# Transposing all rows of a decoder layer's first phase on TensorE, with one load for identity and gain

### What is the reference?

```python
def rmsnorm(x, g):
    xf = x.astype(jnp.float32)
    y = xf * lax.rsqrt(jnp.mean(xf * xf, axis=-1, keepdims=True) + RMS_EPS)
    return (y * g.astype(jnp.float32)).astype(x.dtype)
...
        hn = rmsnorm(h, norm_mix_g)
        z = hn @ w_in + b_in
        za, zg, zu, zv = jnp.split(
            z, [CONV_WIDTH, 2 * CONV_WIDTH, 2 * CONV_WIDTH + GM_WIDTH], axis=-1)
        conv_out = conformer_conv_group(za, zg, conv_w, conv_b, conv_ln_g, conv_ln_b)
        gm_out = gmlp_group(zu, zv, gm_ln_g, gm_ln_b, gm_w_s, gm_b_s)
        h = h + jnp.concatenate([conv_out, gm_out], axis=-1) @ w_out
        h = h + cross_attention(rmsnorm(h, norm_xa_g), mn, xa_wq, xa_wkv, xa_wo)
        h = h + swiglu(rmsnorm(h, norm_ffn_g), ffn_w_gate_up, ffn_w_down)
    return rmsnorm(h, final_norm_g)
```

### Which lines change?

The norm gain is no longer loaded replicated on 128 partitions: one load brings the identity and the gain as 8 rows of 128, VectorE splits the gain into three bf16 parts, TensorE spreads them over the partitions with row selectors, and VectorE copies the sum out. All 16 blocks are transposed by TensorE; ahead of blocks 1 to 3 stand 24, 30 and 36 matmuls of the identity whose result is not used. Rows 4 to 7 are loaded behind the second and third quarter of the GLU weights. Statistics of blocks 0 and 1 are finished one by one, rows 2 and 3 are scaled ahead of the copies of blocks 1 and 2, and the mask of the position weights is loaded once and not eight times. Toeplitz groups 0 and 2 are spread by ScalarE, 1 and 3 by VectorE. `windows` is split in two, so that GpSimd's queue issues its first part ahead of another load.

```diff
+def first_windows(eng, k, g):
     b, n = k.r1.find("halo")
...
+def last_windows(eng, k, g):
...
+    sp.dma_start(out=k.idg[:], in_=k.idg_d).then_inc(k.ld_idg, 16)
     rows(0)
     rows(1)
-    sp.dma_start(out=k.gb1[:], in_=k.g_mix_d.partition_broadcast(128)).then_inc(k.ld_gb1, 16)
     rows(2)
     rows(3)
     sp.dma_start(out=k.vec[:], in_=k.vec_d).then_inc(k.ld_vec, 16)
+
+    sp.wait_ge(k.ld_win["q1"], 16)
     rows(4)
     rows(5)
-
-    sp.wait_ge(k.ld_win["q1"], 16)
+    sp.wait_ge(k.ld_win["q2"], 16)
     rows(6)
     rows(7)
-
-    for g in range(8, NSUB):
-        sp.wait_ge(k.hs.sem, k.hs.count(0, g))
-        sp.dma_start_transpose(out=k.hnT1[:, :, g * 128:(g + 1) * 128], in_=rows1(k, g)[:]).then_inc(k.tr_x[g - 8], 16)
-
-    windows(sp, k, 0)
+    first_windows(sp, k, 0)
+    last_windows(sp, k, 0)
...
 # GpSimd's queue
-    for i in range(4):
-        pool.wait_ge(k.tr_x[i], 16)
-    pool.dma_start(out=k.w_uv[:, 4:8, :], in_=w_in_v[:, 4:8, 1024:2048]).then_inc(k.ld_win["uv1"], 16)
-
-    pool.wait_ge(k.tbd.sem, k.tbd.count(0, 3))
-    pool.dma_start(out=k.tc[:, 0], in_=k.tz_d[:, 2]).then_inc(k.ld_tz[1], 16)
-
     pool.wait_ge(k.rstd.sem, k.rstd.count("halo"))
...
+    for g in range(8, 12):
+        b, n = k.r1.find("A1", g)
+        pool.wait_ge(b.full, n + 1)
+    pool.dma_start(out=k.w_uv[:, 4:8, :], in_=w_in_v[:, 4:8, 1024:2048]).then_inc(k.ld_win["uv1"], 16)
...
+    pool.wait_ge(k.tbda.sem, k.tbda.count(0, 3))
+    pool.dma_start(out=k.tc[:, 0], in_=k.tz_d[:, 2]).then_inc(k.ld_tz[1], 16)
+    for g in range(12, NSUB):
+        b, n = k.r1.find("A1", g)
+        pool.wait_ge(b.full, n + 1)
+    pool.dma_start(out=k.w_uv[:, 0:4, :], in_=w_in_v[:, 0:4, 1024:2048]).then_inc(k.ld_win["uv0"], 16)
+    first_windows(pool, k, 1)
     pool.wait_ge(k.tbd.sem, k.tbd.count(1, 3))
     pool.dma_start(out=k.tc[:, 1], in_=k.tz_d[:, 3]).then_inc(k.ld_tz[2], 16)
-    windows(pool, k, 1)
+    last_windows(pool, k, 1)
...
 # TensorE
-    def A1(t, s):
+    def A1(t, s, idle=0):
         g = 4 * t + s
+        b, n = k.r1.take("A1", g)
+        if n:
+            pe.wait_ge(b.out, n)
+
+        for _ in range(idle):
+            pe.matmul(b.f32(128), lhsT=k.identb[:], rhs=k.identb[:], start=True, stop=True)
         pe.wait_ge(k.hs.sem, k.hs.count(0, g))
...
+    for hf in range(2):
+        b, n = k.r1.take("gain", hf)
+        for j in range(4):
+            sel = k.identb[0:8, 4 * hf + j:4 * hf + j + 1].broadcast_to([8, 128])
+            for m in range(3):
+                i = pe.matmul(b.t[:, j * 128:(j + 1) * 128], lhsT=sel, rhs=k.g8b[m][0:8, :], start=(m == 0), stop=(m == 2))
+        i.then_inc(b.full, 1)
     for s in range(4):
-        A1(0, s)
+        A1(0, s, (0, 24, 30, 36)[s])
...
             glu_value(t, c)
             if t == 0:
                 A1(1, 3)
+            if t in (1, 2) and c in (1, 2):
+                A1(t + 1, 2 * c - 2)
+                A1(t + 1, 2 * c - 1)
...
 # ScalarE
+    def spread(ch, q):
...
+        i = act.activation(out=k.tbd_t[ch][32 * q:32 * q + 32, :, :, t0:t0 + 32], in_=k.tc[32 * q:32 * q + 32, 0, :, :, :],
+                           func=AF.Copy)
...
     square1(0)
+    finish(0, 0, 1)
     square1(1)
-    finish(0, 0, 2)
+    finish(0, 1, 2)
...
+            if t == 2:
+                if c == 0:
+                    act.wait_ge(k.ld_tz[0], 16)
+                    act.wait_ge(k.zero.sem, k.zero.count(0))
+                for q in ((0,), (1, 2), (3,), ())[c]:
+                    spread(0, q)
+            else:
+                if c == 0:
+                    act.wait_ge(k.ld_tz[1], 16)
+                    act.wait_ge(k.zero.sem, k.zero.count(2))
+                spread(2, c)
...
 # VectorE
+    dve.wait_ge(k.ld_idg, 16)
+    i = dve.tensor_copy(out=k.identb[:], in_=k.idg[:, 0:128])
...
+    for hf in range(2):
+        b = full(k.r1, "gain", hf)
+        i = dve.tensor_copy(out=k.gb1[:, hf * 512:(hf + 1) * 512], in_=b.f32())
+        i.then_inc(b.out, 1)
...
     transposed1(0)
+    scaled1(2)
     transposed1(1)
-    scaled1(2)
+    scaled1(3)
     transposed1(2)
-    scaled1(3)
     transposed1(3)
...
+            if t in (1, 2) and c >= 2:
+                transposed1(4 * t + 2 * c)
+                transposed1(4 * t + 2 * c + 1)
             glu(t, c)
-            if t == 1 and c == 3:
-                dve.wait_ge(k.ld_tz[0], 16)
-                dve.wait_ge(k.zero.sem, k.zero.count(0))
-                expand(0)
...
             if t == 3 and c == 0:
-                dve.wait_ge(k.ld_tz[1], 16)
-                dve.wait_ge(k.zero.sem, k.zero.count(2))
-                expand(2)
+
+                dve.wait_ge(k.ld_tz[0], 16)
+                dve.wait_ge(k.zero.sem, k.zero.count(1))
+                expand(1)
```

More of the change, by code:

```diff
@@ L140, in declare @@
     k.wd_d = din("ffn_w_down", [HID, D])
-    k.g_mix_d = din("norm_mix_g", [D])
     k.g_xa_d = din("norm_xa_g", [D])
@@ L149, in declare @@
     k.wst_d = din("wst", [128, 8, 128])
-    k.mask_d = din("maskT", [128, 8, 128])
+    k.mask_d = din("maskT", [128, 128])
     k.bs_d = din("bs_rep", [128, 4, 128])
-    k.ident_d = din("ident", [128, 128])
+    k.idg_d = din("identity_and_gain", [128, 256])
     k.out_d = nc.dram_tensor("out", [TOK, D], F32, kind="ExternalOutput").ap()
@@ L157, in load @@
         return nc.alloc_semaphore("ld_" + name)
-    k.ld_ident, k.ld_vec, k.ld_gb1, k.ld_bs, k.ld_bv = (load(n) for n in ("ident", "vec", "gb1", "bs", "bv"))
+    k.ld_idg = load("identity_and_gain")
+    k.ld_vec, k.ld_bs, k.ld_bv = (load(n) for n in ("vec", "bs", "bv"))
     k.ld_x = [load("x%d" % g) for g in range(NSUB)]
@@ L178, in declare @@
     k.tr_P = [nc.alloc_semaphore("tr_P%d" % i) for i in range(2)]
-    k.tr_x = [nc.alloc_semaphore("tr_x%d" % i) for i in range(8)]
     def flag(name):
@@ L186, in declare @@
     k.zero, k.tbd = flag("toeplitz_zeroed"), flag("toeplitz_spread")
+    k.gsplit = flag("gain_split")
+    k.idb, k.one = flag("identity"), flag("a_one")
+    k.tbda = flag("third_toeplitz_spread")
     k.stat, k.lnr, k.rstd = flag("sum_of_squares"), flag("log_mean_square"), flag("rstd_ready")
@@ L245, in declare @@
     k.wst_f = tile("wst_f", R4 + 20 * KB, [128, 8, 128], F32)
-    k.mask_f = tile("mask_f", R4 + 24 * KB, [128, 8, 128], F32)
+    k.mask_f = tile("mask_f", R4 + 24 * KB, [128, 128], F32)
     k.hsh = tile("hsh", R4 + 28 * KB, [128, D], BF16)
@@ L258, in declare @@
     k.a_t = [tile("a%d" % i, R6 + 12 * KB + KB * i, [128, 512], BF16) for i in range(2)]
+    k.idg = tile("idg", R6 + 14 * KB + 512, [128, 256], F32)
+    k.g8r = [tile("g8r%d" % i, R6 + 12 * KB + 512 * (i + 1), [128, 128], F32) for i in range(2)]
+    k.g8b = [tile("g8b%d" % i, R6 + 13 * KB + 512 + 256 * i, [128, 128], BF16) for i in range(2)]
+    k.g8b.append(tile("g8b2", R6 + 10 * KB, [128, 128], BF16))
     k.hnTh = tile("hnTh", R6 + 14 * KB, [128, 8, 32], BF16)
@@ L318, in declare, with block_before, own_block @@
     return k
[L321 to L330, removed]
+def block_before(eng, k, g, c, n, lo, hi, sem):
+    eng.dma_start(out=k.win[c // 2][0:64, c % 2:c % 2 + n, g, lo:hi, :],
+                  in_=k.aTT[64 * g:64 * g + 64, c:c + n, lo:hi, :]).then_inc(sem, 16)
+def own_block(eng, k, g, c, n, lo, hi, sem):
+    eng.dma_start(out=k.win[c // 2][64:128, c % 2:c % 2 + n, g, lo:hi, :],
+                  in_=k.aTT[64 * g:64 * g + 64, c:c + n, lo + 1:hi + 1, :]).then_inc(sem, 16)
+def first_windows(eng, k, g):
     b, n = k.r1.find("halo")
@@ L337, in windows @@
     eng.wait_ge(k.aT.sem, k.aT.count(NT1 - 2, 1))
-    own_block(0, 2, 0, last, k.ld_win01[g])
+    own_block(eng, k, g, 0, 2, 0, last, k.ld_win01[g])
     eng.wait_ge(k.aT.sem, k.aT.count("halo"))
-    block_before(0, 2, 0, last + 1, k.ld_win01[g])
+    block_before(eng, k, g, 0, 2, 0, last + 1, k.ld_win01[g])
+def last_windows(eng, k, g):
+    last = 16 * (NT1 - 1)
     for c in range(2):
         eng.wait_ge(k.aT.sem, k.aT.count(NT1 - 1, c))
-        block_before(c, 1, last + 1, 64, k.ld_win2[c][g])
-        own_block(c, 1, last, 64, k.ld_win2[c][g])
+        block_before(eng, k, g, c, 1, last + 1, 64, k.ld_win2[c][g])
+        own_block(eng, k, g, c, 1, last, 64, k.ld_win2[c][g])
     b, n = k.r1.find("glu", NT1 - 1, "a", 3)
@@ L349, in windows @@
         eng.wait_ge(k.aT.sem, k.aT.count(NT1 - 1, c))
-        block_before(c, 1, 0, 64, k.ld_win2[c][g])
-        own_block(c, 1, 0, 64, k.ld_win2[c][g])
+        block_before(eng, k, g, c, 1, 0, 64, k.ld_win2[c][g])
+        own_block(eng, k, g, c, 1, 0, 64, k.ld_win2[c][g])
 def sync_program(sp, k):
@@ L474, in pool_program @@
     w_in_v = k.w_in_d.rearrange("(k p) n -> p k n", p=128)
-    pool.dma_start(out=k.identb[:], in_=k.ident_d).then_inc(k.ld_ident, 16)
     def rows(g):
@@ L495, in pool_program @@
     pool.memset(k.ones_b[:], 1.0).then_inc(k.ones.sem, k.ones.hit())
-    for i in range(4):
-        pool.wait_ge(k.tr_x[i], 16)
```

(104 more changed lines are left out.)

### What does the profiler show before the change?

The page is one execution under the profiler, slowest core; times in us unless marked ns, Lnnn a source line. Parts: engine busy times, 40 slices in busy tenths (PEclk is TensorE's granted clock), DMA queues, the critical chain, the costliest instruction groups (busy, mean ns, idle before and its releaser), DMA issues.

```text
span 858.8 us, 12508 instructions; the slowest of 8 cores (844.9 to 858.8 us)
## 1 busy us (share of the span) xinstructions
PE 801.3 (93%) x4119; PEld 383.5 (45%) x4192; DVE 440.6 (51%) x675; ACT 292.7 (34%) x575; POOL 86.7 (10%) x100
## 2 busy tenths in 40 slices
PE   1869889999999979999999999999999999999996
PEld 1424464444466434444444444444444444444443
DVE  2487476788746746676633323333233333325447
ACT  3482166567863534443111111111111111134444
POOL 6004232462000010000100001000010000000000
PEclk9998879999999989999999999999999999999999
DMA  9999933009792797454790008500085000002114
GB/s 193 287 214 156 211 62 66 1 2 194 135 168 44 130 158 126 79 111 78 116 162 1 1 1 122 99 1 1 1 123 99 1 0 1 1 1 98 50 73 172
DMA packets 86303, 75.98 MB, mean 88 GB/s; under 512 B 60928, under 2 KB 69376, under 8 KB 86112
## 3 DMA queue, kind: packets, MB, share of 16 engines
q0 software_dynamic: 21440, 42.11, 28.1%
q1 hardware_dynamic: 64800, 33.06, 17.9%
HBM read 82.01 MB, written 8.39 MB: 105 GB/s over the span
## 4 chain that ended last, share of the span: by engine, by line
PE 83%; DMA 8%; issue 3%; DVE 3%; ACT 2%; SPq 1%; POOL 1%; DVEq 0%; ACTq 0%; POOLq 0%
PE psA L601 40%; PE psB L601 39%; DMA sb_w_glu<-w_in 2%; DMA sb_hnT<-sb_hs 2%; DMA sb_h<-x 1%; DMA sb_win<-sb_aTT 1%; SPq L375 1%; PE psA L837 1%; PE psB L837 1%; ACT sb_junk L959 1%; PE psA L734 0%; PE psB L734 0%; PE psA L864 0%; DVE sb_ytmp L1421 0%; PE psB L864 0%
## 5 line engine op out<-in xcount | busy, mean ns | idle before, releaser
L1504 DVE TENSOR_TENSOR sb_h<-psB,sb_h 128x512 f32<-128x512 f32 x111 | 75.8, 690 | 63.9 <-PE psB L601 63.9
L959 ACT ACTIVATE sb_junk<-sb_h 128x1024 bf16<-128x1024 f32 x63 | 66.5, 1055 | 73.1 <-DVE sb_h L1504 53.6
L1637 DVE TENSOR_TENSOR sb_hmid<-psA,sb_sg 128x512 bf16<-128x512 f32 x45 | 31.1, 691 | 116.0 <-PE psA L601 106.3
L1207 ACT ACTIVATE sb_sg<-psB 128x512 f32<-128x512 f32 x44 | 26.3, 597 | 174.0 <-PE psB L601 168.8
L601 PE MATMUL psB<-sb_wd,sb_hmid 128*128 128x512 bf16 x353 | 85.0, 379 | 0.3
L601 PE MATMUL psA<-sb_hnT,sb_wu 128*128 128x512 bf16 x354 | 84.4, 379 | 0.4
L1207 ACT ACTIVATE sb_sg<-psA 128x512 f32<-128x512 f32 x44 | 26.2, 597 | 170.3 <-PE psA L601 170.3
L601 PE MATMUL psA<-sb_hnT,sb_wg 128*128 128x512 bf16 x346 | 82.3, 379 | 1.5 <-DMA sb_hnT<-sb_hs 1.1
L601 PE MATMUL psA<-sb_wd,sb_hmid 128*128 128x512 bf16 x339 | 82.3, 379 | 1.4 <-DVE sb_hmid L1637 1.1
L1637 DVE TENSOR_TENSOR sb_hmid<-psB,sb_sg 128x512 bf16<-128x512 f32 x43 | 29.7, 691 | 104.4 <-PE psB L601 101.2
L601 PE MATMUL psB<-sb_hnT,sb_wg 128*128 128x512 bf16 x344 | 82.4, 379 | 0.4
(11 more groups left out here) (192 smaller groups left out, 945.1 us busy)
## 6 DMA issues: line engine op xcount, KB each, us to landing
out<-sb_yb SPq DMA_DIRECT2D x15, 512.0 KB, 2.6
sb_h<-x SPq DMA_DIRECT2D x8, 512.0 KB, 12.8
sb_h<-x POOLq DMA_DIRECT2D x8, 512.0 KB, 37.1
sb_wg<-ffn_w_gate_up POOLq DMA_DIRECT2D x2, 1536.0 KB, 14.4
sb_wu<-ffn_w_gate_up POOLq DMA_DIRECT2D x2, 1536.0 KB, 22.1
sb_wd<-ffn_w_down POOLq DMA_DIRECT2D x2, 1536.0 KB, 28.7
sb_w_glu<-w_in POOLq DMA_DIRECT2D x4, 512.0 KB, 23.1
sb_w_uv<-w_in POOLq DMA_DIRECT2D x2, 1024.0 KB, 10.5
```

Of the source, the lines that this page charges most:

```text
L959: i = act.activation(out=junk[:], in_=k.h[:, g, :], func=AF.Square, accum_out=k.stat_t[:, si, g:g + 1])
L1207: act.activation(out=k.sgb[m % 2][:], in_=b.f32(), func=AF.Silu).then_inc(b.out, 1)
L1504: i = dve.tensor_tensor(out=k.h[:, g, hf * 512:(hf + 1) * 512], in0=b.f32(), in1=k.h[:, g, hf * 512:(hf + 1) * 512], op=ALU.add)
L1637: dve.tensor_tensor(out=k.hmid[i % 2][:, c, :], in0=b.f32(), in1=k.sgb[m % 2][:], op=ALU.mult).then_inc(b.out, 1)
```

### How fast was the old version?

| what | value |
|---|---|
| time, median of 3 runs | 872.62 us (856.83 to 930.05) |
| profiled execution, its own time | 859.84 us |
| its span, slowest core | 858.8 us (cores 844.9 to 858.8) |
| TensorE busy | 801.3 us, 93% of the span |
| VectorE / ScalarE / GpSimd busy | 440.6 / 292.7 / 86.7 us |
| chain that ended last | PE 83%, DMA 8%, issue 3%, DVE 3%, ACT 2% |

### What was predicted before the run?

Loads, a DMA transpose wait and the convolution's windows were taken to bound TensorE in the first phase; 2.5 + 6.0 - 4.9 + 1.5 + 4.2 + 3 = 12.3 us, less 2 us, gave 848 us, range 836 to 865.

### Faster or slower?

The kernel now needs 2.1% more time.

The changed kernel took 879.54 us in the median of 7 runs (867.08 to 890.33), beside 872.62 us of before; the ratio is 1.021, 95% interval [1.016, 1.026]. In three of the four executions behind that ratio two or four cores ran at a mean granted clock of 0.953 to 0.957, for reasons that no run here explains, so the text compares only cores at 0.975 or more; in executions without such slow cores, on another chip, the ratio was 1.013 [1.009, 1.017]. The profiled execution took 867.08 us, span 866.0 us (cores 858.5 to 866.0, clocks 0.976 to 0.987).

A forecast was written before the change was run, and what follows sets the result against it.

The forecast's parts named there:

- reserve: Over the whole sum of 12.3 us: 2 us, by estimate, will be given back, leaving 10 us off 857 to 860.
- The start: Load ahead of the first GLU matmul at 24.95 us: dropping the gain's 512 KB, at 200 GB/s, wins 2.5 us.
- the strongest way to the other side: First-phase loads: rows 4 to 7, held back, land late; second tile starts about 8 us later, TensorE idles, about 868 us.
- The transposes: GLU's third tile: the 6.0 us DMA transpose wait goes, 64 TensorE transposes cost 4.9 us, steadier clock wins some 1.5 us.
- about even: VectorE in the first phase: gets eight copies more and gives eight Toeplitz copies to ScalarE, so no net cost.
- The windows: Ahead of the convolution: windows and the late w_uv load both come earlier, so the whole 4.2 us wait goes.
- The convolution: Convolution at granted clock 0.59: without the gap ahead the clock holds better, winning 3 us, not a full clock's 6.

### Why was the prediction wrong?

I forecast 848 us, some 10 us less than before; the changed kernel reaches the gMLP 10 us later (first gMLP matmul at 126.8 us and not 116.7, means of eight cores) and took 1.3% more time where both ran on a second chip (870.7 and 859.7 us). So 20 us have to be accounted for: a loss of 10 that I did not expect, and a gain of 10 that did not come.

**The main cause of the loss is the order of two groups of loads.** The change holds four row loads back behind weight quarters, and it chains a 1 MB weight load, which GpSimd's queue lets out ahead of the convolution's window copies, behind ScalarE's new Toeplitz copies. With both orders put right and all else of the change kept, the kernel took 860.6 us, 1.001 [0.999, 1.003] of the time before, while the changed kernel on the same chip took 870.7 us, 1.013 [1.009, 1.017] of it. That is 10 of its 11 us.

**The gain did not come even so.** 860.6 us is what the kernel took before, and not 848. The steps of the sum in us up to the first gMLP matmul, as means over eight cores, a minus for time won (the forecast gave 2 us of its sum back as a reserve; the last column is from the second chip, where the changed kernel came to +11.2):

| step | forecast | changed kernel | with both orders put right |
|---|---|---|---|
| start, up to the second tile | -2.5 | +5.0 | +1.5 |
| from there to the last GLU matmul (transposes, clock) | -2.6 | +0.9 | +0.9 |
| wait for the windows | -4.2 | +4.3 | -1.4 |
| convolution | -3.0 | -0.1 | -0.1 |
| sum | -12.3 | +10.1 | +0.9 |

Step by step:

- *The start, 2.5 us won from the gain's 512 KB.* The first GLU matmul came 1.0 us earlier in the mean and the first part of the GLU, the matmuls ahead of the transposes of blocks 4 and 5, ended 2.1 us earlier (31.3 and not 33.4 us), but the second tile started 5.0 us later. Rows 4 and 5, held behind the second weight quarter, reached ScalarE at 29.4 us and not 23.5 in the mean (28.40 and 25.16 on the slowest core), and TensorE of the slowest core stood still for 4.36 us; its granted clock was 0.81 from 36 to 47 us. Putting the row loads back alone brought the second tile forward by 3.9 us. The prediction names this mechanism as the strongest way to the other side, for about 868 us (it had the second tile 8 us later, and 5.0 came), and leaves it out of the sum; it belonged there. The profile before said so, as its DMA engines were busy all the time from 10 to 60 us, for instance here (us and instructions of PE, PEld, DVE, ACT, POOL, then clock, DMA share, GB/s):

```profile
25.00:44.50 19.50, 17.83 (x94) 8.53 (x96) 10.39 (x13) 10.50 (x20) 0.00 (x0) 1.00 1.04 300
```

  A load held back there is late by what overtakes it. Even with the rows early, the start won nothing: with both orders right seven of eight cores then waited 1.3 to 3.9 us for the last quarter of the GLU weights, and started their second tile 21.6 us after their first GLU matmul in the mean; the core without that wait took 18.6 us, and the kernel before 19.3. The sum took away what bound the start without asking what comes last next.
- *The transposes, 6.0 us won, 4.9 us paid, 1.5 us of clock.* From the second tile's start to the last GLU matmul the kernel took 52.5 us before and 53.5 after. The wait for the DMA transpose went, as forecast (5.6 us in the mean), and sixteen transposes cost 0.9 us of TensorE, some 3.6 us for all 64 by estimate, less than forecast. But TensorE now waits 0.9 to 1.5 us at a time for VectorE's scaled rows and copies, 3.9 us on the slowest core and 4.3 in the mean. These waits stood at nothing in the sum. The step that failed was to call VectorE "about even" by its busy time: the scaled rows and copies of blocks 8 to 15 now stand in the chain ahead of TensorE's own transposes, while the Toeplitz copies that went had not been in it. The busy time of VectorE does not show what it waits for itself, either:

```profile
54.18 3.34 DVE L1375 SCALAR_TENSOR_TENSOR sb_hs1w<-sb_h,sb_rstd,sb_gb 128x1024 bf16<-128x1024 f32 x2 [4.43 <-ACT sb_rstd L1005]
```

  For these first two blocks of the third tile it stood still for 4.43 us until ScalarE had the statistics, and the change had put the sum of squares of the halo rows, 1.2 us, ahead of them. No run tried that alone.
- *The windows, 4.2 us won, since the late weight load "comes earlier".* This failed outright: the wait grew from 4.1 to 8.4 us. I took the load to follow its space, free at 81 us once TensorE had transposed the rows. In GpSimd's program it stands behind a wait for ScalarE's Toeplitz copies, so it was asked for at 86.08 us, 3 us later than before, and on the slowest core the DMA engines moved nothing from 83.0 to 85.2 us; then they were full, at 1.05 of their time from 100 to 109.5 us, while TensorE waited. The window copies that GpSimd asks for behind the load landed late, the first of 392 KB after 18.5 us. Swapping the two requests alone cut the wait from 9.0 to 2.3 us on two cores; putting the weight load behind the windows cut it from 8.4 to 2.3 us on six. With the load asked for early, at 81.37 us, the equal copy of SyncE's queue, asked for 3 us behind it, took 8.5 us; it took 4.1 where it was asked for ahead of the load. The Trainium skill, "DMA: Bandwidth & Descriptors", section "Queues, rings and completion order", says that each DMA engine takes turns between the queues that it has work for; the 8.5 us beside the 4.1 us agree. How much of the late windows is the place in the queue and how much the shared engines, the runs do not separate. Moving the last windows ahead of the last Toeplitz load and of the wait for VectorE also cut TensorE's wait, to 5.6 us, but that load then came 7 us late for the fourth channel group.
- *The convolution, 3 us won from a better clock.* Nothing: 17.4 us before, 17.3 after, 17.3 with both orders right. With hardly a gap ahead of it (1.2 us, on a core with the weight load behind the windows) the granted clock was 0.77 and not 0.59, and the matmuls took as long.

What the runs do not settle: what the unused identity matmuls at the start are worth, and the waits for VectorE in the middle tiles; neither was tried.

### What carries over to other kernels?

A load is asked for when the engine that asks reaches it, not when its space is free: for each load that a change moves, read the waits ahead of it in the program of that queue, and what in the same queue comes behind it. DMA engines that move nothing for 2 us, in front of a stretch at 1.05 in which TensorE idles, were here the sign of a load let out too late. Where the DMA engines are full, a load held back is not free: put the consumer's wait into the sum, not into the list of risks. And a wait that goes is worth no more than the distance to the next one: here the last weight quarter and VectorE's scaled rows stood right behind.

### What did the runs show of the hardware?

The convolution's 256 matmuls of 64 columns did not follow the granted clock. Core 7 with the weight load behind the windows (us and instructions of PE, PEld, DVE, ACT, POOL, then clock, DMA share, GB/s):

```profile
100.50:117.80 17.30, 15.05 (x257) 14.38 (x258) 12.03 (x18) 10.17 (x14) 2.83 (x5) 0.77 0.85 184
```

17.30 us at 0.77, beside 17.20 us at 0.60 in the changed kernel. The weight loads (second pair, 14.38 us) are busy nearly as long as the matmuls, and four groups of bank copies on VectorE and ScalarE run in the same time; which of these sets the pace was not tried.

The same Toeplitz copy, 32x2048 in bf16, takes 1.91 us on ScalarE and 0.69 us on VectorE; the changed kernel's timelines:

```profile
94.87 1.91 ACT L1037 ACTIVATE sb_tbd<-sb_tc 32x2048 bf16<-32x2048 bf16 x1 [6.09 <-DMA sb_tc<-tz]
```

```profile
93.77 0.69 DVE L1432 COPY sb_tbd<-sb_tc 32x2048 bf16<-32x2048 bf16 x1
```

So eight copies moved are not an even trade between the engines, and GpSimd stood still for 6.85 us until ScalarE's first four were done, ahead of the weight load. The Trainium skill, "VectorE: DVE Perf Modes", section "What auto-detection actually checks", says that VectorE takes its fastest mode for a single source copied within SBUF if all data are 16-bit with a step of one and the outermost sizes of source and destination are even or equal; the 0.69 us agree with a mode faster than one element per cycle at the 0.96 GHz that the page gives, which would be 2.1 us by estimate.

Two scaled rows of 128x1024 took VectorE 2.48 us at 33.47 us, where GpSimd had no work, and 3.34 and 4.04 us at 54.18 and 58.92 us, where GpSimd scaled the halo rows (54.72 to 60.67 us). In the kernel before, a pair took 3.34 us at 65.27 us, beside the same work of GpSimd from 66.35 us on, and 2.44 us at 72.81 us, after it. The slower pairs go with GpSimd's work in both traces; no run takes it away.
